# Matrix memory step of a decoder layer: prompt state products move from the request loop to the change of heads, numerators and denominators from the change of heads into the request loop, keys and values get a second buffer

## The chip, the cores and the metric

One core of one Trainium2 chip. The metric is the device time of one execution in microseconds (us). The kernel before takes 1699.43 us, the median of 3 runs (1693.66 to 1702.66).

## The reference, cut to what matters

One inference step of a two-layer decoder: 256 prompt tokens and 8 sample requests of 4 tokens each go through the same weights, in float32. Layer 0 mixes tokens with an mLSTM (matrix memory) block, layer 1 with a gated MLP; each layer ends in a hierarchical mixture of experts. The change lies in layer 0's mixer, which has 4 heads of 512 elements. For one head of one request, with the chunk's queries `q`, keys `k` and values `v`:

```python
s = q @ k.T * exp(log_d - m_t)                          # scores, decayed and masked
num = s @ v + inter * (q @ c_prev)                      # numerators
den = sum(s) + inter * (q @ n_prev)                     # denominators
h = num / maximum(abs(den), exp(-m_t))                  # the mixer's rows
wk = w * k
c_new = decay * c_prev + wk.T @ v                       # 512 x 512 state, an output
n_new = decay * n_prev + sum(wk)                        # normaliser, an output
```

The prompt starts from a zero state, so its `c_new` is only the product `wk.T @ v`. The 8 sample requests bring a state of 512 x 512 float32 (1 MB) for each head, which is read from memory, used in `q @ c_prev`, updated and written back: 32 MB in and 32 MB out.

## The kernel before, in words

The engines' programs are written by hand and meet at semaphores; each engine runs its instructions in the order written. Up to line 897 come the input norm, the up projection, the convolution, queries, keys, values and gates. Then the matrix memory stage runs `for h in range(H)` on TensorE (lines 901 to 995), ScalarE (578 to 635) and VectorE (1364 to 1442). Afterwards come the z projection (`dense("z", ...)`, line 1012), the down projection (1016) and the first mixture of experts.

In one head TensorE does, in this order:

- the **change of heads**: it spreads the gates over the partitions (line 904), transposes the head's keys to rows of tokens (911), computes the values by token (`values_by_token`, 873), waits for the weighted keys `wk` (VectorE, 1369) and for the values `vtok` (ScalarE, 594), and spreads the sample requests' keys and values over partitions in four products (923). ScalarE copies each of the four to bfloat16 (602) and VectorE splits it into two bfloat16 parts (`parts`, 1389 to 1392), which are the operands `wk8` and `v8` of the state updates.
- the **request loop**, `for b in range(NB)` over 8 requests: it waits for the request's 1 MB state; four products of the queries with it (974), which pile up in bank 4; four products that form the update of the state (983) in banks 5, 6, 1 and 2, each waiting until VectorE has used that bank's last one. VectorE then scales the state and adds the update in four instructions (1427). Behind each request TensorE does one more piece of work, `between(b)`: the scores (879 to 885) behind request 0 (from the second head on; those of head 0 come earlier), the four tiles of the prompt's state (929) behind requests 1 to 4, the prompt's normaliser (949) behind 5, the samples' normaliser (954) behind 6, and the prompt's numerators and the column sums for its denominators (959 to 964) behind 7. Behind request 0 VectorE makes the parts 2 and 3 and turns the scores into weights `stw` (1400, 1407).
- the **end of the head**: VectorE updates the samples' normaliser (1435) and forms the prompt's reciprocal denominators `rden` (1412 to 1417) in a chain of five small instructions, for which TensorE waits (986); then TensorE sums the samples' denominators (987 to 990), adds up the samples' numerators (993, 994; the first needs ScalarE's copy `snum` of bank 4, line 625), and ScalarE scales the numerators into rows (631, 635). The next change of heads starts behind that.

Each tile of the prompt's state goes through ScalarE (610) into one of two buffers `cst` and out by a DMA that ScalarE issues (612); tile n waits for the store of tile n-2.

SyncE's queue moves the requests' states through a ring of six 1 MB places: for request q it waits for the update of q, issues the store of q, waits until the store of q-1 has landed and issues the load of q+5 into its place (318 to 327). The last steps load pages of the z weights instead. Behind the stage it waits for all numerators and for all stores of the prompt's state, loads the last z page, and then the pages of the down projection (331 to 339). GpSimd masks the gate weights (473 to 477) and moves the samples' normalisers in and out (479 to 482).

The lines that say how a head is laid out, on TensorE:

```python
                for b in range(NB):
                    pe.wait_ge(s(f"c_landed{q % 6}"), 16 * (q // 6 + 1))
                    # 4 products with the state, 4 products of the update
                    between(b)
                pe.wait_ge(s("rden"), 2 * h + 1)
```

Of the kernel before, what the change touches and what calls it, by code (L numbers as in the profile page):

```python
# [48 lines left out]
SCATTER = (3, 6, 7)  # L49
TOKROW = (3, 4, 5, 3)  # L50
# [19 lines left out]
def build(nc, A, O):  # L70

    with ExitStack() as ctx:
# [95 lines left out]
        vtok = at(high, 6144, 3, DH)  # L168
        wk = at(high, 7680, 3, DH)
# [99 lines left out]

        def rows_of(j):  # L270

            return xtk[:, j, :] if j < 2 else xts
# [5 lines left out]
        def _(sp):  # L278
# [224 lines left out]
        def _(act):  # L503
# [74 lines left out]
            for h in range(H):  # L578
# [3 lines left out]
                if h > 0:  # L582
                    act.wait_ge(s("stw"), 3 * h)
                act.activation(ew[:, 0:256], B[0][:, 0:256], ACT.Exp, scale=-1.0, bias=tm[:, 0, h:h + 1]) \
# [4 lines left out]
                               bias=tm[0:NS, 2, h:h + 1]).then_inc(s("e_ready"), 1)  # L589
                act.wait_ge(s("v_mm"), h + 1)  # L590
                if h > 0:
                    act.wait_ge(s("num_mm"), 2 * h)
                for j, (_, n) in enumerate(TOK):
                    act.activation(vtok[0:n, j, :], B[4 + j][0:n, :], ACT.Copy).then_inc(s("vtok"), 1)

                for n in range(4):
                    act.wait_ge(s("spread_mm"), 4 * h + n + 1)
                    if n < 2 and h > 0:
                        act.wait_ge(s("parts"), 8 * h)
                    elif n >= 2:  # L600
                        act.wait_ge(s("parts"), 8 * h + 2 * (n - 1))
                    act.activation(y16[:, n % 2, :], B[SPREAD[n]][:, :], ACT.Copy).then_inc(s("y1"), 1)

                def prompt_state_out(i):

                    n = MH * h + i
                    act.wait_ge(s("cp_mm"), n + 1)
                    if n >= 2:
                        act.wait_ge(s(f"cp_stored{i % 2}"), 16 * (n // 2))
                    act.activation(cst[:, i % 2, :], B[(0, 7)[i % 2]][:, :], ACT.Copy).then_inc(s("cp_out"), 1)  # L610
                    act.wait_ge(s("cp_out"), n + 1)
                    act.dma_start(O["C_p"][0, 0, h, 128 * i:128 * i + 128, :], cst[:, i % 2, :]) \
                        .then_inc(s(f"cp_stored{i % 2}"), 16)

                prompt_state_out(0)
                prompt_state_out(1)
                prompt_state_out(2)
                prompt_state_out(3)
# [3 lines left out]
                act.activation(nst[:], B[0][0:1, :], ACT.Copy).then_inc(s("np_out"), 1)  # L622

                act.wait_ge(s("c_mm"), 32 * (h + 1))
                act.activation(snum, B[4][:, :], ACT.Copy).then_inc(s("snum"), 1)
                act.wait_ge(s("np_out"), h + 1)
                act.dma_start(O["n_p"][0, :, h, :], nst[:]).then_inc(s("np_stored"), 16)

                act.wait_ge(s("rden"), 2 * h + 1)
                for j in range(2):  # L630
                    act.activation(hhp[h][:, j, :], B[1 + j][:, :], ACT.Copy, scale=rden[:, j:j + 1]) \
                        .then_inc(s("hh"), 1)
                act.wait_ge(s("num_mm"), 2 * h + 2)
                act.wait_ge(s("rden"), 2 * h + 2)
# [90 lines left out]
        def _(pe):  # L725
# [141 lines left out]
            def values_by_token(h):  # L867

                for j, (t0, t) in enumerate(TOK):
                    for i in range(MH):  # L870
                        m = MH * h + i
                        lhs = xe[:, m, 3 + t0:3 + t0 + t] if j < 2 else xms[:, m, :]
                        ins = mm(B[4 + j][0:t, 128 * i:128 * i + 128], lhs, bd[:, 2, m, :], start=True, stop=True)
                ins.then_inc(s("v_mm"), 1)
# [26 lines left out]
            for h in range(H):  # L901
                if h > 0:
                    pe.wait_ge(s("np_out"), h)
                mm(B[0][:, 0:NT + 8 + NS], ident[0:4, h:h + 1].to_broadcast([4, P]), catA[:, :],
                   start=True, stop=True).then_inc(s("bc_mm"), 1)
                if h > 0:
                    pe.wait_ge(s("hh"), 3 * h - 1)
                    pe.wait_ge(s("rden"), 2 * h)
# [4 lines left out]
                if h > 0:  # L913
                    pe.wait_ge(s("c_new"), 32 * h)
                    pe.wait_ge(s("hh"), 3 * h)
                    values_by_token(h)
                    pe.wait_ge(s("ns_out"), h)

                pe.wait_ge(s("wk"), 3 * h + 3)
                pe.wait_ge(s("vtok"), 3 * h + 3)  # L920
                pe.wait_ge(s("e_ready"), 3 * h + 3)
                for n in range(4):
                    mm(B[SPREAD[n]][:, :], spread[0:NS, n // 2, :], (wk, vtok)[n % 2][0:NS, 2, :],  # L923
                       start=True, stop=True).then_inc(s("spread_mm"), 1)

                def prompt_state(i, bank):

                    for j in range(2):
                        ins = mm(B[bank][:, :], wk[:, j, 128 * i:128 * i + 128], vtok[:, j, :],  # L929
                                 start=(j == 0), stop=(j == 1))  # L930
                    ins.then_inc(s("cp_mm"), 1)

                def between(b):

                    if b == 0 and h > 0:
                        scores(h)
                    elif b == 1:
                        pe.wait_ge(s("parts"), 8 * h + 7)
                        prompt_state(0, 0)
                    elif b == 2:  # L940
                        pe.wait_ge(s("stw"), 3 * h + 3)
                        prompt_state(1, 7)
                    elif b in (3, 4):
                        pe.wait_ge(s("cp_out"), MH * h + b - 2)
                        prompt_state(b - 1, (0, 7)[b - 3])
                    elif b == 5:
                        pe.wait_ge(s("cp_out"), MH * h + 3)
                        for j in range(2):
                            ins = mm(B[0][0:1, :], ones[:, 0:1], wk[:, j, :], start=(j == 0), stop=(j == 1))
                        ins.then_inc(s("np_mm"), 1)  # L950
                    elif b == 6:

                        pe.wait_ge(s("cp_out"), MH * h + 4)
                        mm(B[7][0:NB, :], bmask[0:NS, 0:NB], wk[0:NS, 2, :], start=True, stop=True) \
                            .then_inc(s("ns_mm"), 1)
                    elif b == 7:

                        pe.wait_ge(s("c_new"), 32 * h + 28)
                        mm(B[1][:, :], stw[:, 0:128], vtok[:, 0, :], start=True, stop=True)
                        mm(B[2][:, :], stw[:, 128:256], vtok[:, 0, :], start=True, stop=False)  # L960
                        mm(B[2][:, :], stw[:, 256:384], vtok[:, 1, :], start=False, stop=True)
                        mm(B[3][:, 0:1], stw[:, 0:128], ones[:, 0:1], start=True, stop=True)
                        mm(B[3][:, 1:2], stw[:, 128:256], ones[:, 0:1], start=True, stop=False)
                        mm(B[3][:, 1:2], stw[:, 256:384], ones[:, 0:1], start=False, stop=True) \
                            .then_inc(s("num_mm"), 1)

                pe.wait_ge(s("qz"), 2 * h + 1)
                for b in range(NB):  # L970
# [14 lines left out]
                    between(b)  # L985
                pe.wait_ge(s("rden"), 2 * h + 1)
                mm(B[3][0:NS, 2:3], stw[0:NS, 384:416], ones[0:NS, 0:1], start=True, stop=False)
                pe.wait_ge(s("qz"), 2 * h + 2)
                for i in range(MH):
                    mm(B[3][0:NS, 2:3], ew[:, 32 * i:32 * i + 32], ones[:, 0:1], start=False, stop=(i == MH - 1))  # L990
# [3 lines left out]
                mm(B[4][0:NS, :], stw[0:NS, 384:416], vtok[0:NS, 2, :], start=False, stop=True) \  # L994
                    .then_inc(s("num_mm"), 1)

            pe.wait_ge(s("hh"), 3 * H)
            pe.wait_ge(s("c_new"), 32 * H)
            pe.wait_ge(s("np_out"), H)
            pe.wait_ge(s("ns_out"), H)  # L1000
# [784 lines left out]
```

## Time and profile before

| what | value |
|---|---|
| median of 3 runs | 1699.43 us |
| the profiled execution's own time | 1700.31 us |
| its span (first to last instruction) | 1698.6 us |
| mean granted TensorE clock | 0.892 of full speed |
| TensorE matmul, busy | 1401.0 us (82%) |
| VectorE, ScalarE, GpSimd, busy | 545.8, 186.0, 30.7 us |
| DMA moved | 532.82 MB, mean 314 GB/s |

The matrix memory stage lies between 150 and 391 us of the span. A granted clock of 1.00 is 2.4 GHz, 0.50 is 1.2 GHz; a stretch with a value between them had both. In timeline rows the columns are start, duration, engine, line, instruction, operand tiles (out<-in), shapes, the number of records in a row of the same kind, and in brackets the idle time before it and the instruction that ended it. A float32 product is two records, a transpose or a bfloat16 product one.

### The profile page before, as it was taken

What the parts mean: (1) busy time and instruction counts of PE and PEld (TensorE: products, weight loads), DVE (VectorE), ACT (ScalarE), POOL (GpSimd) and SP (SyncE); (2) the same over time, 40 slices, a digit from 0 to 9 for tenths busy, and PEclk for the clock granted to TensorE, in tenths of its full rate; (3) what the DMA queues carried; (4) which work ended last, traced back from release to release, by engine and by line L of the source; (5) the groups of instructions that cost most, each with busy time, mean ns of one, the idle gap of its engine ahead of it and who ended that gap; (6) DMA issues with size and microseconds to landing.
All of it is one profiled execution on the core that took longest, in us unless ns stands there. A gap on an engine that the chain in (4) does not pass through costs nothing.

```text
span 1698.6 us, 18668 instructions
## 1 busy us (share of the span) xinstructions
PE 1401.0 (82%) x7663; PEld 787.2 (46%) x7663; DVE 545.8 (32%) x1239; ACT 186.0 (11%) x416; POOL 30.7 (2%) x66
## 2 busy tenths in 40 slices
PE   6997998999999985686668689999998559666767
PEld 4764244336666542243233257777654224323324
DVE  4634664674322222022022223461232102202222
ACT  0233111112002000000000031210200000000001
POOL 2101000000000000000000000000000000000000
PEclk9997776888999998797798899999999889879879
DMA  6320867979483699999999995536379999999994
GB/s 200 112 87 7 307 243 281 368 273 342 131 359 126 254 423 429 428 428 428 429 428 429 429 400 190 177 106 248 140 294 427 428 427 427 429 429 429 428 428 204
DMA packets 101341, 532.82 MB, mean 314 GB/s; under 512 B 6409, under 2 KB 24009, under 8 KB 76365
## 3 DMA queue, kind: packets, MB, share of 16 engines
q1 hardware_dynamic: 97472, 526.25, 76.6%
q10 hardware_dynamic: 3360, 5.09, 1.0%
q8 instruction: 44, 0.72, 0.2%
q0 software_dynamic: 448, 0.62, 0.2%
q14 instruction: 17, 0.14, 0.0%
HBM read 492.45 MB, written 39.49 MB: 313 GB/s over the span
## 4 chain that ended last, share of the span: by engine, by line
PE 62%; DMA 28%; DVE 5%; issue 2%; ACT 2%; SPq 1%; DVEq 0%; ACTq 0%
DMA arena<-in_moe_w_up 26%; PE bank L789 23%; PE bank L1076 10%; PE bank L1098 5%; PE bank L1056 3%; PE bank L1111 3%; PE bank L974 2%; PE bank L923 2%; PE bank L929 1%; PE bank L983 1%; PE bank L1084 1%; SPq L368 1%; DVE arena L1427 1%; PE bank L731 1%; DMA arena<-in_state_mlstm_C 1%
## 5 line engine op out<-in xcount | busy, mean ns | idle before, releaser
L1076 PE MATMUL bank<-arena,hT 128*32 128x512 f32 x2048 | 267.3, 681 | 189.5 <-DMA arena<-in_moe_w_up 178.1
L789 PE MATMUL bank<-hT,arena 128*128 128x288 f32 x1024 | 258.4, 414 | 6.1 <-DVE hT L1256 4.6
L1076 PEld LDWEIGHTS bank<-arena,hT 128*32 128x32 f32 x2048 | 75.8, 123 | 367.3 <-issue 366.9
L789 PEld LDWEIGHTS bank<-hT,arena 128*128 128x128 f32 x1024 | 196.6, 193 | 62.3 <-issue 5.1
L1589 DVE TENSOR_TENSOR arena<-arena,bank 64x512 f32<-64x512 f32 x32 | 22.1, 692 | 527.2 <-ACT arena L672 527.2
L1056 PE MATMUL bank<-arena 128*128 128x128 f32 (+1 forms) x864 | 153.8, 308 | 1.2 <-DVE arena L1564 0.9
L1098 PE MATMUL bank<-arena 128*32 128x512 f32 x1024 | 131.6, 660 | 21.2 <-DVE arena L1593 21.2
L1056 PEld LDWEIGHTS bank<-arena 128*128 128x128 f32 (+1 forms) x864 | 117.3, 187 | 48.7 <-issue 14.4
L789 PE MATMUL bank<-arena 128*128 128x288 f32 x512 | 129.1, 411 | 0.0
L789 PEld LDWEIGHTS bank<-arena 128*128 128x128 f32 x512 | 96.9, 191 | 31.2 <-issue 3.5
L672 ACT ACTIVATE arena<-bank 64x512 f32<-64x512 f32 x32 | 18.8, 588 | 752.1 <-PE bank L1076 752.1
L1427 DVE SCALAR_TENSOR_TENSOR arena<-arena,bank 128x512 f32<-128x512 f32 x128 | 87.1, 743 | 31.5 <-PE bank L983 31.5
L1098 PEld LDWEIGHTS bank<-arena 128*32 128x32 f32 x1024 | 39.3, 119 | 89.0 <-issue 89.0
L1111 PE MATMUL bank<-arena 128*128 128x288 f32 x256 | 70.1, 418 | 5.5 <-DVE xT L1622 3.9
L1582 DVE TENSOR_TENSOR hT<-bank,gpk 128x512 f32<-128x512 f32 x36 | 24.9, 691 | 133.2 <-PE bank L1056 133.2
L1111 PEld LDWEIGHTS bank<-arena 128*128 128x128 f32 x256 | 46.1, 189 | 35.7 <-issue 15.1
L1622 DVE TENSOR_TENSOR xT<-xT,bank 128x288 f32<-128x288 f32 x128 | 55.6, 453 | 16.6 <-PE bank L1111 12.4
L1084 PE MATMUL bank<-ident,arena 64*128 64x64 f32 x256 | 35.7, 280 | 24.0 <-DVE arena L1589 22.9
L1084 PEld LDWEIGHTS bank<-ident,arena 64*128 64x128 f32 x256 | 31.2, 189 | 44.2 <-DVE arena L1589 37.4
L974 PE MATMUL bank<-arena 128*32 128x512 f32 x256 | 42.4, 687 | 0.5 <-DMA arena<-in_state_mlstm_C 0.5
L983 PE MATMUL bank<-arena 32*128 32x512 bf16 x128 | 38.7, 416 | 3.6 <-DVE arena L1427 3.6
L1668 DVE TENSOR_TENSOR arena<-bank,arena 128x288 f32<-128x288 f32 x32 | 14.6, 456 | 70.0 <-PE bank L789 70.0
(339 smaller groups left out, 1082.8 us busy)
## 6 DMA issues: line engine op xcount, KB each, us to landing
arena<-in_moe_w_gate SPq DMA_DIRECT2D x64, 2048.0 KB, 29.9
arena<-in_moe_w_up SPq DMA_DIRECT2D x64, 2048.0 KB, 31.9
arena<-in_moe_w_down SPq DMA_DIRECT2D x64, 2048.0 KB, 24.6
arena<-in_state_mlstm_C SPq DMA_DIRECT2D x32, 1024.0 KB, 8.3
out_C_s<-arena SPq DMA_DIRECT2D x32, 1024.0 KB, 10.2
arena<-in_mlstm_w_up SPq DMA_DIRECT2D x8, 2048.0 KB, 10.2
arena<-in_cmlp_w_in SPq DMA_DIRECT2D x8, 2048.0 KB, 17.7
arena<-in_mlstm_w_down SPq DMA_DIRECT2D x4, 2048.0 KB, 18.5
```

Source lines behind the costliest of these rows:

```text
L789: ins = mm(B[m % 4][:, 0:NT], w[:, k, 128 * i:128 * i + 128], rhs(k), start=(k == 0), stop=(k == kt - 1))
L923: mm(B[SPREAD[n]][:, :], spread[0:NS, n // 2, :], (wk, vtok)[n % 2][0:NS, 2, :], start=True, stop=True).then_inc(s("spread_mm"), 1)
L974: mm(B[4][NS * i:NS * i + NS, :], qz[:, i, NS * b:NS * b + NS], cview(q)[:, i, :], start=(b == 0), stop=(b == NB - 1), skip_group_check=True)
L983: mm(B[UPD[n]][:, :], wk8[g:g + 32, b // 4, 128 * i:128 * i + 128], v8[g:g + 32, b // 4, :], start=True, stop=True).then_inc(s("c_mm"), 1)
L1056: ins = mm(B[6 + k // 4][:, QUAD * (k % 4):QUAD * (k % 4) + QUAD], rows_of(j)[:, 128 * k:128 * k + 128], sel[0:t, buf, j, :], start=(j == ...
L1076: ins = mm(B[j][CAP * i:CAP * i + CAP, :], xq[h][:, k, CAP * e:CAP * e + CAP], w[i][:, k, :], start=(k == 0), stop=(k == KD - 1), skip_gro ...
L1084: ins = mm(B[2][:, 256 * j + 64 * f:256 * j + 64 * f + 64], sg[64:P, j, 128 * f:128 * f + 128], ident[64:P, 64:P], start=True, stop=True)
L1098: ins = mm(B[4 + c][r:r + CAP, :], hxT[:, j, 64 * f + CAP * e:64 * f + CAP * e + CAP], w[e][:, f, 512 * c:512 * c + 512], start=(f == 0), ...
L1111: mm(B[SCATTER[m % 3]][:, 0:NT], ysb[:, m // 4, 128 * (m % 4):128 * (m % 4) + 128], wpair[:, buf, m // 4, :], start=True, stop=True).then_ ...
L1427: stt(c, c, decb[:, h, b:b + 1], B[UPD[MH * b + i]][:, :], ALU.mult, ALU.add).then_inc(s("c_new"), 1)
L1582: tt(xq[buf][:, 4 * c:4 * c + 4, :], B[6 + c][:, :].rearrange("p (k c) -> p k c", k=4), gpk[:, L, 4 * c:4 * c + 4].unsqueeze(2).to_broadca ...
L1622: tt(xT[:, m, :], xT[:, m, :], B[SCATTER[m % 3]][:, 0:NT], ALU.add).then_inc(s("moe_add"), 1)
```

## The change

The state products of the prompt leave the request loop. Tile 0 is computed behind the next head's keys, tile 1 behind the samples' numerators, tile 2 between the two pairs of spread products and tile 3 behind them; for the last head tiles 1 to 3 are computed behind the first three tiles of the z projection. All use bank 7. The prompt's numerators (now in banks 0 and 7) and all column sums for denominators, the samples' too, move from the end of the head to the place behind request 2; VectorE forms all denominators at once behind the update of request 3 and updates the samples' normaliser behind that of request 6. The gates, keys and values of the next head are computed before the samples' numerators of this one. `wk` and `vtok` exist twice, for even and odd heads. ScalarE's order follows. SyncE loads the last z page before it waits for the stores of the prompt's state.

```diff
+VALUES = ((5, 6, 4), (5, 6, 0))
@@ tiles
-        vtok = at(high, 6144, 3, DH)
-        wk = at(high, 7680, 3, DH)
+        vtoks = [at(high, 6144, 3, DH), at(arena, after + 5632, 2, DH)]
+        wks = [at(high, 7680, 3, DH), at(arena, after + 6656, 3, DH)]
+        vts = [vtoks[0][0:NS, 2, :], arena[0:NS, 15872:15872 + DH]]
@@ SyncE
-            sp.wait_ge(s("num_mm"), 2 * H)
+            sp.wait_ge(s("nums_mm"), H)
+            sp.wait_ge(s("cv_stored"), 32)
+            load_z(3)
             for i in range(2):
                 sp.wait_ge(s(f"cp_stored{i}"), 16 * 8)
-            sp.wait_ge(s("cv_stored"), 32)
-            load_z(3)
@@ ScalarE
+            weights(0)
+            values_out(0)
+            for n in range(4):
+                first_parts(0, n)
+            for h in range(H):
+                act.wait_ge(s("rden"), h + 1)
+                for j in range(2):
+                    act.activation(hhp[h][:, j, :], B[(0, 7)[j]][:, :], ACT.Copy, scale=rden[:, j:j + 1]) \
+                        .then_inc(s("hh"), 1)
                 act.wait_ge(s("np_mm"), h + 1)
...
                 act.wait_ge(s("c_mm"), 32 * (h + 1))
                 act.activation(snum, B[4][:, :], ACT.Copy).then_inc(s("snum"), 1)
...
+                if h + 1 < H:
+                    weights(h + 1)
+                prompt_state_out(h, 0)
+                if h + 1 < H:
+                    values_out(h + 1)
+                act.wait_ge(s("nums_mm"), h + 1)
                 act.activation(hhs[h][0:NS], B[4][0:NS, :], ACT.Copy, scale=rden[0:NS, 2:3]).then_inc(s("hh"), 1)
+                if h + 1 < H:
+                    prompt_state_out(h, 1)
+                    first_parts(h + 1, 0)
+                    first_parts(h + 1, 1)
+                    prompt_state_out(h, 2)
+                    first_parts(h + 1, 2)
+                    first_parts(h + 1, 3)
+                    prompt_state_out(h, 3)
 
             for m in range(KI):
                 act.wait_ge(s("z_mm"), m + 1)
                 act.activation(zs[:, m, :], B[m % 4][:, 0:NT], ACT.Silu).then_inc(s("zs"), 1)
+                if m < 3:
+                    prompt_state_out(H - 1, m + 1)
@@ TensorE
+            def prompt_state(h, i):
+
+                if i == 0:
+                    pe.wait_ge(s("ns_out"), h + 1)
+                else:
+                    pe.wait_ge(s("cp_out"), MH * h + i)
+                for j in range(2):
+                    ins = mm(B[7][:, :], wks[h % 2][:, j, 128 * i:128 * i + 128], values_of(h, j),
+                             start=(j == 0), stop=(j == 1))
+                ins.then_inc(s("cp_mm"), 1)
+
+            def between(h, b):
+
+                if b == 0 and h > 0:
+                    pe.wait_ge(s("cp_out"), MH * h)
+                    scores(h)
+                elif b == 2:
+
+                    pe.wait_ge(s("parts"), 8 * h + 8)
+                    pe.wait_ge(s("stw"), 3 * h + 3)
+                    v0, v1 = values_of(h, 0), values_of(h, 1)
+                    mm(B[0][:, :], stw[:, 0:128], v0, start=True, stop=True)
+                    mm(B[7][:, :], stw[:, 128:256], v0, start=True, stop=False)
+                    mm(B[7][:, :], stw[:, 256:384], v1, start=False, stop=True)
...
+                    ins.then_inc(s("num_mm"), 1)
+                elif b == 5:
+                    pe.wait_ge(s("hh"), 3 * h + 2)
+                    for j in range(2):
+                        ins = mm(B[0][0:1, :], ones[:, 0:1], wks[h % 2][:, j, :], start=(j == 0), stop=(j == 1))
+                    ins.then_inc(s("np_mm"), 1)
+                elif b == 6:
+                    mm(B[7][0:NB, :], bmask[0:NS, 0:NB], wks[h % 2][0:NS, 2, :], start=True, stop=True) \
+                        .then_inc(s("ns_mm"), 1)
...
-                    between(b)
-                pe.wait_ge(s("rden"), 2 * h + 1)
...
+                    between(h, b)
+                if h + 1 < H:
+                    weights(h + 1)
+                    keys_by_token(h + 1)
+                prompt_state(h, 0)
+                if h + 1 < H:
+                    pe.wait_ge(s("c_new"), 32 * (h + 1))
+                    pe.wait_ge(s("e_ready"), 3 * (h + 2))
+                    values_by_token(h + 1)
 
                 pe.wait_ge(s("snum"), h + 1)
                 mm(B[4][0:NS, :], fold, snum, start=True, stop=False)
-                mm(B[4][0:NS, :], stw[0:NS, 384:416], vtok[0:NS, 2, :], start=False, stop=True) \
-                    .then_inc(s("num_mm"), 1)
...
+                mm(B[4][0:NS, :], stw[0:NS, 384:416], vts[h % 2], start=False, stop=True) \
+                    .then_inc(s("nums_mm"), 1)
+                if h + 1 < H:
+                    prompt_state(h, 1)
+                    spread_rows(h + 1, 0)
+                    prompt_state(h, 2)
+                    spread_rows(h + 1, 2)
+                    prompt_state(h, 3)
...
+            def behind_z(m):
+
+                if m < 3:
+                    prompt_state(H - 1, m + 1)
+                if m >= ZLAG:
+                    hidden(m - ZLAG)
@@ VectorE
-                if h > 0:
-                    dve.wait_ge(s("num_mm"), 2 * h)
+                if h > 1:
+                    dve.wait_ge(s("cp_mm"), MH * (h - 1))
...
+                def denominators():
+                    dve.wait_ge(s("num_mm"), h + 1)
+                    for j, (_, n) in enumerate(TOK):
+                        ts(dden[0:n, j:j + 1], B[3][0:n, j:j + 1], -1.0, None, ALU.mult).then_inc(s("dden"), 1)
...
+                    dve.reciprocal(rden[:, 0:2], dden[:, 0:2])
+                    dve.reciprocal(rden[0:NS, 2:3], dden[0:NS, 2:3]).then_inc(s("rden"), 1)
...
                         scores_and_normaliser()
...
+                    elif b == 3:
+                        denominators()
+                    elif b == 6:
+                        sample_normaliser()
```

## Rows read from the trace of the kernel before

**Rows 1.** Stretches of TensorE: length, busy (records), clock, DMA share, GB/s.
```profile
167.14:201.02 33.88, 32.37 (x119) 0.80 0.69 249
201.02:228.30 27.28, 24.30 (x74) 0.63 0.80 308
228.30:262.33 34.03, 32.60 (x144) 0.90 0.80 281
262.33:289.61 27.28, 24.30 (x73) 0.63 0.80 305
289.61:323.10 33.49, 32.59 (x143) 0.90 0.80 282
323.10:346.53 23.43, 20.45 (x74) 0.73 0.94 361
346.53:380.56 34.03, 33.13 (x144) 0.88 0.79 276
380.56:391.17 10.61, 8.03 (x28) 0.72 1.02 353
```

**Rows 2.** TensorE in order of time, in the changes of heads.
```profile
282.63 7.05 PE L923 MATMUL bank<-arena 32*128 32x512 f32 x8 [1.84 <-ACT arena L594]
...
323.10 1.51 PE L959 MATMUL bank<-arena 128*128 128x512 f32 x2
...
329.35 0.22 PE L987 MATMUL bank<-ones,arena 32*32 32x1 f32 x2 [1.14 <-DVE small L1417]
...
332.69 1.46 PE L904 MATMUL bank<-arena,ident 4*128 4x328 f32 x2
...
334.08 2.82 PE L911 MATMUL bank<-ident,arena 128*128 128x128 f32 x12
336.69 3.27 PE L873 MATMUL bank<-arena 128*128 128x128 f32 x24
341.80 4.80 PE L923 MATMUL bank<-arena 32*128 32x512 f32 x8 [1.84 <-ACT arena L594]
```

**Rows 3.** TensorE in order of time, in the request loop of head 2.
```profile
301.74 1.06 PE L974 MATMUL bank<-arena 128*32 128x512 f32 x8
302.73 1.03 PE L983 MATMUL bank<-arena 32*128 32x512 bf16 x4
303.70 1.98 PE L929 MATMUL bank<-arena 128*128 128x512 f32 x4
...
315.32 1.45 PE L949 MATMUL bank<-arena,ones 128*1 128x512 f32 x3
...
322.13 0.39 PE L983 MATMUL bank<-arena 32*128 32x512 bf16 x1 [0.63 <-DVE arena L1427]
```

**Rows 4.** VectorE in order of time, head 2.
```profile
292.19 2.72 DVE L1427 SCALAR_TENSOR_TENSOR arena<-arena,bank 128x512 f32<-128x512 f32 x4 [2.94 <-PE bank L983]
294.83 0.74 DVE L1389 SCALAR_TENSOR_TENSOR arena<-arena,bank 128x512 f32<-128x512 bf16 x1
...
300.04 2.72 DVE L1427 SCALAR_TENSOR_TENSOR arena<-arena,bank 128x512 f32<-128x512 f32 x4
...
307.03 2.72 DVE L1427 SCALAR_TENSOR_TENSOR arena<-arena,bank 128x512 f32<-128x512 f32 x4 [1.15 <-PE bank L983]
...
323.96 0.73 DVE L1435 SCALAR_TENSOR_TENSOR arena<-arena,bank 8x512 f32<-8x512 f32 x1
```

**Rows 5.** Stretches of TensorE chosen for the clock; columns as in rows 1.
```profile
160.00:174.50 14.50, 14.48 (x32) 0.50 0.08 30
...
201.00:204.00 3.00, 3.00 (x5) 0.50 1.05 409
...
334.10:337.20 3.10, 3.10 (x16) 0.50 1.05 404
```

**Rows 6.** The page: DMA issues, KB each, median us from issue to landing.
```profile
arena<-in_state_mlstm_C SPq DMA_DIRECT2D x32, 1024.0 KB, 8.3
...
out_C_p<-arena ACTq DMA_DIRECT2D x16, 256.0 KB, 6.0
```

More of the change, by code:

```diff
@@ L268, in sample_view, with values_of @@
             return t[:, XS:XE].rearrange("p (b x) -> p b x", x=7)
+        def values_of(h, j):
+            return vtoks[h % 2][:, j, :] if j < 2 else vts[h % 2]
         def rows_of(j):
@@ L576, in _, with weights @@
             act.wait_ge(s("tm"), 10)
-            for h in range(H):
+            def weights(h):
                 act.wait_ge(s("bc_mm"), h + 1)
@@ L589, in _, with values_out @@
                                bias=tm[0:NS, 2, h:h + 1]).then_inc(s("e_ready"), 1)
+            def values_out(h):
                 act.wait_ge(s("v_mm"), h + 1)
-                if h > 0:
-                    act.wait_ge(s("num_mm"), 2 * h)
                 for j, (_, n) in enumerate(TOK):
[L594 to L602, printed above, removed]
@@ L615, in _, with first_parts @@
[L615 to L618, printed above, removed]
+                    act.activation(values_of(h, j)[0:n], B[VALUES[h > 0][j]][0:n, :], ACT.Copy).then_inc(s("vtok"), 1)
+            def first_parts(h, n):
+                act.wait_ge(s("spread_mm"), 4 * h + n + 1)
+                if n < 2 and h > 0:
+                    act.wait_ge(s("parts"), 8 * h)
+                elif n >= 2:
+                    act.wait_ge(s("parts"), 8 * h + 2 * (n - 1))
+                act.activation(y16[:, n % 2, :], B[SPREAD[n]][:, :], ACT.Copy).then_inc(s("y1"), 1)
@@ L900, in _, with weights @@
             pe.wait_ge(s("masks"), 2)
-            for h in range(H):
+            def weights(h):
                 if h > 0:
@@ L912, in _, with spread_rows @@
                 ins.then_inc(s("k_mm"), 1)
+            def spread_rows(h, first):
+                if first == 0:
+                    pe.wait_ge(s("wk"), 3 * h + 3)
+                    pe.wait_ge(s("vtok"), 3 * h + 3)
+                for n in (first, first + 1):
+                    mm(B[SPREAD[n]][:, :], spread[0:NS, n // 2, :], (wks[h % 2][0:NS, 2, :], vts[h % 2])[n % 2],
+                       start=True, stop=True).then_inc(s("spread_mm"), 1)
+            def prompt_state(h, i):
[7 more added lines that the diff above has]
+                ins.then_inc(s("cp_mm"), 1)
@@ L913, in _ @@
+            weights(0)
+            keys_by_token(0)
+            spread_rows(0, 0)
+            spread_rows(0, 2)
+            for h in range(H):
+                pe.wait_ge(s("qz"), 2 * h + 1)
                 if h > 0:
-                    pe.wait_ge(s("c_new"), 32 * h)
                     pe.wait_ge(s("hh"), 3 * h)
[L916 to L964, printed above, removed]
-                            .then_inc(s("num_mm"), 1)
@@ L1004, in hidden @@
                 pe.wait_ge(s("hn"), 3 * h + 3)
+                if m == 0:
+                    pe.wait_ge(s("c_new"), 32 * H)
                 if m >= 2:
@@ L1010, in hidden, with before_z @@
                 ins.then_inc(s("hn_tr"), 1)
+            def behind_z(m):
[3 more added lines that the diff above has]
+                    hidden(m - ZLAG)
+            def before_z(k):
+                if k == 0:
+                    pe.wait_ge(s("parts"), 8 * H)
+                    pe.wait_ge(s("rden"), H)
             dense("z", 4, 4, 512, KD, lambda k: hT[:, k, :], "z_mm", lambda m: pe.wait_ge(s("zs"), m + 1),
-                  after=lambda m: hidden(m - ZLAG) if m >= ZLAG else None)
+                  first=before_z, after=behind_z)
             for m in range(KI - ZLAG, KI):
```

85 lines of the change are left out of this document (37 added, 48 removed).

## The prediction

> **What bounds the kernel now.** I cut the stage into its request loops and its changes of heads, from the first state product of a head to its last update product and on to the next head [rows 1]. The four loops take 33.9, 34.0, 33.5 and 34.0 us, the three changes 27.3, 27.3 and 23.4, the end behind the last loop 10.6. TensorE is busy in 32 to 33 us of a loop and in all but 3 of a change, so its order of work is the path. In the changes it works at a mean clock of 0.63 to 0.73. The DMA engines' share is about 0.80 over loop and change together: 49 us of a period of 61, so they have slack, but not without end.
>
> Inside a loop two engines alternate. One request costs TensorE 1.0 us for the state products, 1.0 for the update products and 1.95 for a tile of the prompt's state, about 3.9 together [rows 3]; VectorE's four updates take 2.7, behind which it waits 1.15 for TensorE [rows 4]. So the tiles cost time behind requests 2 to 4. Behind request 1 they do not: VectorE is then busy for 5.2 us with parts and score weights (294.83 to 300.04) and TensorE would otherwise wait for it. In a change TensorE runs numerators and sums (323.10 to 328.2, 5.1 us, largely at the low clock), waits 1.14 for the denominators, adds the samples' numerators, spreads gates, transposes keys (2.8), computes values (3.3), waits 1.84 for their copy and does the spread products (7.05 at the low clock) [rows 2].
>
> **The change, the loop.** Removed: four tiles, 7.9 us of TensorE. Added behind request 2: the numerators with their sums, 5.1 us, plus 0.5 for the samples' sums. Moved to VectorE's path: the denominators (TensorE's wait for the five old instructions is 1.14 [rows 2]; eight in place of five give 1.1 to 1.8, I take 1.3) and the samples' normaliser, 0.73 [rows 4]. Walk heads 1 to 3 from the first state product at 0: VectorE starts at 1.4, ends request 0 at 4.1, parts and weights at 9.3, request 1 at 12.0. TensorE has nothing from about 8 (request 0: 2, scores: 3, request 1: 2, state products of request 2: 1); it waits for request 1's updates one by one and is through with request 2 at 12.4. Numerators and sums last until 18.0. Only then come request 3's products, and VectorE, idle since 14.7, starts it at 19.3: a wait of 4.6 us that is new. Request 3 ends at 22.0, denominators 23.3, requests 4 and 5 at 26.0 and 28.7. TensorE has waited for them and does the normaliser product from 26.3: 1.9 at the high clock (two products of the width of those in rows 3), 3.8 at the low, 3.2 taken; state products 1.5 (1.0 to 1.9). VectorE starts request 6 at 31.4, ends at 34.1, normaliser 34.8; the last update product falls at 36.6. Against the loops of rows 1 that is +2.6, +3.1, +2.6. Head 0 starts at the low clock, 1.2 later at the first update, so 37.9 and +4.0. **Loops: +12.3.**
>
> **The change of heads.** Gates spread and keys transposed at the low clock, 1.46 and 2.82; tile 0, partly low, 2.85 (1.95 to 3.9); values 3.0 (a little under the 3.27 of rows 2, which began low); samples' numerators 2.0 (two products, priced as a tile); three tiles 5.9; spread products at the high clock half of 7.05, 3.5. Sum 21.6. Waits that go: 1.14 for the denominators, 1.84 for the values' copy, which now lies under the numerators and tile 1. Keys by VectorE, `parts` 0 and 1 and GpSimd's masks lie under TensorE's tiles; their cover is the tiles, without which the old waits would be back. Against 27.3, 27.3, 23.4: **-13.2.** What is queued behind new waits: ScalarE's copy and store of a tile sit between the spread copies, so a late store would delay the parts and, by bank 7, the scores. The store of tile 1 has about 7 us before tile 3's copy needs its buffer; stores land in 6.0 [rows 6]. I cost it at nothing; were it 2 late, +2 a change. The four store issues a head and the one of the normaliser stay on ScalarE's queue, which idles. SyncE's order changes only behind the stage: the z page earlier, the down pages behind the last tile's store, long before their use; nothing.
>
> **The end.** Tile 0 and the samples' numerators, 3.0 + 3.5, replace 10.6: **-4.1.** Tiles 1 to 3 go into the z stage, which TensorE fills: **+5.9**, their copies hidden.
>
> Sum: 12.3 - 13.2 - 4.1 + 5.9 = +0.9 us. The profiled execution took 1700.3, 0.9 above the median, so it would become 1701.2 and the median **1700.3**: no change that can be told (about 0.5%, 8.5 us, is what a measurement here can tell).
>
> **The clock decides.** In the loops before, the clock is high from the first tiles on and falls at the end, behind short waits for VectorE (0.63 and then about 0.3 [rows 3]); in 201 to 204 it is low though DMA and TensorE are both busy [rows 5]. From 160.0 to 174.5 TensorE is busy throughout with spread, state and update products and stays low; it rose only behind the tiles. At 334.1 to 337.2, low, it did transposes, then rose [rows 5, 2]. So I expect low in the numerators and around requests 5 and 6, where TensorE waits for VectorE, and a rise in the transposes or tile 0.
> The Trainium skill speaks against this change here: its page "TensorE: Matmul & The Clock Gate", section "A second HAM failure mode: psum-queue depth-cycling", says that frequent short idle times of TensorE between groups of matmuls make the clock swing between its levels. The trace agrees: the longest wait ahead of the fall was 0.63 us. The same page, section "HAM oscillation — how this bites in real kernels", lays the fall at long gaps such as a wait for a DMA; by that alone the clock would hold in the new loop, the first rival below.
>
> **Rivals.** *The clock holds (faster).* For it: during requests 5 and 6 before, without tiles, it stayed high until the waits came. Against: the waits now come at nearly every request. The normaliser product and request 6's state products cost 1.9 and 1.0, so the loop ends 1.9 earlier, four times 7.6; a change begun high takes 18.5, three times 3.1; with the end some 18.5 in all: 1682. With the numerators high too (4.1 for 5.6) 1676. Half of it gives 1691.
> *The clock stays low to the end of the loop and through tile 0 (slower).* Place: requests 5 to 7 with normaliser products. Then a request costs TensorE 1.9 + 1.9, more than VectorE's 2.7. Normaliser products 3.8 and 1.9 and state products 1.9 twice move the end from 36.6 to 39.9, four times 13.2, and about 1.5 in each change: +18, 1718. It decides if the normaliser product (one output row) does not lift the clock; nothing in rows 5 says it does. Half of it, 1709, is the point where slower begins.
> *The ring binds.* If loop and change shrank to 50 us, the DMAs' 49 us would be the bound; loads take 8.3 [rows 6], and request 7's, issued behind request 2's update, has some 15. So it costs nothing unless the first rival holds, whose gain it would then cap.
> *The stores of the tiles bind* a change, 2 each: 1706.
>
> **Numbers.** Forecast 0.45, its own range 1691 to 1709; clock holds 0.28; clock stays low 0.22; ring or stores 0.05. The range 1680 to 1716 takes in most of the two clock rivals. Faster by over 0.5% (below 1691): 0.31, most of the first rival and the lower edge of the forecast; same 0.43; slower (above 1708) 0.26.
>
> **What would show it.** Loops of 36 to 38 us from first state product to last update product, with VectorE idle 4 to 5 us ahead of request 3 and TensorE idle some 3 us ahead of the numerators; changes of 21 to 22; an end of 6 to 7; a z stage 6 longer. The low clock in numerators and behind request 5. Wrong: loops under 34 or over 39; changes over 24 or under 19; a wait of TensorE on a tile's copy or store, or on a state's landing.

## The result, and the profile after

The changed kernel takes 1691.43 us (median of 13 runs, 1689.75 to 1692.93) against 1697.83 us for the kernel before (13 runs, 1693.66 to 1702.66): ratio 0.996, 95% interval 0.9949 to 0.9971. It is faster by 6.4 us, 0.4%, where I had forecast +0.9. The profiled execution of the changed kernel took 1690.29 us, near the fast end of its runs, that of before 1700.31, slower than 9 of its 13 runs, so the two traces are 10 us apart and not 6.

The same stretches of TensorE as in [rows 1], now of the kernel after (length, busy and records, granted clock, DMA share, GB/s): a request loop and a change of heads in turn, then the end behind the last loop and the z stage. The last line is the z stage of the kernel before.

```profile
166.82:203.32 36.50, 32.87 (x124) 0.68 0.71 256
203.32:223.03 19.71, 19.71 (x67) 0.91 0.98 367
223.03:258.13 35.10, 29.74 (x148) 0.90 0.85 290
258.13:277.84 19.71, 19.71 (x68) 0.91 1.02 385
277.84:312.83 34.99, 29.74 (x148) 0.90 0.86 298
312.83:334.24 21.41, 21.41 (x68) 0.84 0.92 356
334.24:370.21 35.97, 31.14 (x149) 0.86 0.82 284
...
370.38:375.88 5.50, 5.50 (x9) 0.69 1.03 358
375.88:446.76 70.88, 70.88 (x288) 1.00 0.63 217
...
391.17:458.96 67.79, 67.79 (x274) 0.97 0.62 210
```

The changes are full of work and went from a clock of 0.63, 0.63 and 0.73 to 0.91, 0.91 and 0.84. The loops grew, though they hold less work: TensorE is busy for 29.7 us of 35.1 in head 1. The z stage, with three tiles more in it, took 70.9 us in place of 67.8. From the first state product to the end of the z stage TensorE runs the same products in both kernels. Summed over these lines and those of [rows 1], it is busy 275.6 us before and 260.7 after: the same work took 14.9 us less, while the idle time grew by 2.8.

TensorE in order of time in head 1 of the kernel after: its wait ahead of request 2's update products, the numerators, request 7 and the change of heads. The last two lines are tile 0 in the changes behind head 0 and behind head 2. Columns as in [rows 2].

```profile
233.18 0.38 PE L1015 MATMUL bank<-arena 32*128 32x512 bf16 x1 [2.11 <-DVE arena L1492]
...
235.68 2.08 PE L973 MATMUL bank<-arena 128*128 128x512 f32 x2
237.55 1.92 PE L974 MATMUL bank<-arena 128*128 128x512 f32 x2
239.26 1.91 PE L975 MATMUL bank<-arena 128*128 128x512 f32 x2
...
250.30 1.45 PE L988 MATMUL bank<-arena,ones 128*1 128x512 f32 x3
...
257.47 0.38 PE L1015 MATMUL bank<-arena 32*128 32x512 bf16 x1 [0.99 <-DVE arena L1492]
...
258.13 1.11 PE L930 MATMUL bank<-arena,ident 4*128 4x328 f32 x2
259.17 2.82 PE L940 MATMUL bank<-ident,arena 128*128 128x128 f32 x12
261.78 1.96 PE L959 MATMUL bank<-arena 128*128 128x512 f32 x4
263.58 2.94 PE L897 MATMUL bank<-arena 128*128 128x128 f32 x24
...
206.79 2.15 PE L959 MATMUL bank<-arena 128*128 128x512 f32 x4
...
316.58 3.57 PE L959 MATMUL bank<-arena 128*128 128x512 f32 x4
```

VectorE in the same loop (its first line holds the updates of requests 1 and 2): it waits 5.94 us ahead of request 3's updates (243.66) and only 0.83 ahead of request 6's (253.39).

```profile
232.38 5.35 DVE L1492 SCALAR_TENSOR_TENSOR arena<-arena,bank 128x512 f32<-128x512 f32 x8
243.66 2.72 DVE L1492 SCALAR_TENSOR_TENSOR arena<-arena,bank 128x512 f32<-128x512 f32 x4 [5.94 <-PE bank L1015]
...
253.39 2.72 DVE L1492 SCALAR_TENSOR_TENSOR arena<-arena,bank 128x512 f32<-128x512 f32 x4 [0.83 <-PE bank L1015]
```

The waits of TensorE's products over the stage (engine and line, what they waited for, us in total, times, longest) did not shrink. Before:

```profile
PE bank L923 <- ACT arena L594: 5.5, 3, 1.8
PE bank L987 <- DVE small L1417: 4.6, 4, 1.1
PE bank L983 <- DVE arena L1427: 3.6, 8, 0.6
PE bank L923 <- DVE arena L1369: 2.3, 1, 2.3
```

After:

```profile
PE bank L1015 <- DVE arena L1492: 18.7, 33, 2.1
PE bank L949 <- DVE arena L1422: 2.2, 1, 2.2
```

These are 16.0 us before, 18.5 with three short waits that are not shown, and 20.9 after. The removed waits came back inside the loop, as waits of update products for VectorE. What differs for the better is the clock at which the work between them runs. That was the question for the experiments: is the gain the clock, and is the new order worth anything without it?

### The profile page after: what moved, and what is told of

The parts are those of the page before. It is cut to its first block, busy times and chain, and to the rows that moved or that the text cites. A ratio compares the mean times of both kernels' runs of the same rounds, so it can differ in the third digit from the quotient of the medians.

```text
span 1688.5 us, 18668 instructions
## 1 busy us (share of the span) xinstructions
PE 1388.7 (82%) x7663; PEld 776.9 (46%) x7663; DVE 542.0 (32%) x1239; ACT 186.1 (11%) x416; POOL 31.1 (2%) x66
## 4 chain that ended last, share of the span: by engine, by line
PE 59%; DMA 27%; DVE 9%; issue 2%; ACT 1%; SPq 1%; DVEq 0%; ACTq 0%
DMA arena<-in_moe_w_up 27%; PE bank L813 23%; PE bank L1129 10%; PE bank L1151 5%; DVE arena L1492 3%; PE bank L1109 3%; PE bank L1164 3%; PE bank L959 2%; PE bank L1137 1%; PE bank L949 1%; SPq L374 1%; PE bank L1006 1%; PE bank L755 1%; PE bank L1015 1%; PE bank L940 1%
## 5 line engine op out<-in xcount | busy, mean ns | idle before, releaser
L1129 PE MATMUL bank<-arena,hT 128*32 128x512 f32 x2048 | 271.0, 689 | 188.5 <-DMA arena<-in_moe_w_up 175.8
L1151 PE MATMUL bank<-arena 128*32 128x512 f32 x1024 | 130.2, 653 | 21.6 <-DVE arena L1651 20.6
L1015 PE MATMUL bank<-arena 32*128 32x512 bf16 x128 | 44.4, 422 | 19.1 <-DVE arena L1492 18.7
L1015 PEld LDWEIGHTS bank<-arena 32*128 32x128 bf16 x128 | 10.3, 95 | 69.7 <-DVE arena L1492 49.7
```

Of the source, the lines that this page charges most:

```text
L1015: mm(B[UPD[n]][:, :], wk8[g:g + 32, b // 4, 128 * i:128 * i + 128], v8[g:g + 32, b // 4, :], start=True, stop=True).then_inc(s("c_mm"), 1)
L1129: ins = mm(B[j][CAP * i:CAP * i + CAP, :], xq[h][:, k, CAP * e:CAP * e + CAP], w[i][:, k, :], start=(k == 0), stop=(k == KD - 1), skip_gro ...
L1151: ins = mm(B[4 + c][r:r + CAP, :], hxT[:, j, 64 * f + CAP * e:64 * f + CAP * e + CAP], w[e][:, f, 512 * c:512 * c + 512], start=(f == 0), ...
```

## Experiments

All ratios are to the kernel before, run beside the experiment on the same chip. "Unused products" are bfloat16 matmuls of constants into a free bank, whose result nobody reads.

**The changed kernel again.**

> The changed kernel once more, as the control for the three kernels beside it. Both theories: about 0.996 of the kernel before (the runs so far gave 1691.4 against 1697.8 us).

1692.20 us, 0.9953 (0.994 to 0.9965). It is the control of the next three. Its trace has the same loops and changes within 0.2 us; the 2.7 us by which that execution was slower lie almost all ahead of the stage, which begins at 169.25 in place of 166.82. The experiments behind these three had no changed kernel beside them and are set against it by their ratios.

**The old order, its waits at the end of a head filled.**

```diff
+                        if n == 30:
+                            pe.wait_ge(s("np_out"), h + 1)
+                            fill(3)
...
+                fill(5)
                 pe.wait_ge(s("rden"), 2 * h + 1)
...
+                pe.wait_ge(s("e_ready"), 3 * h + 3)
+                fill(8 if h > 0 else 5)
                 pe.wait_ge(s("wk"), 3 * h + 3)
```

> The kernel before with unused bfloat16 products (128x512, bank 0) in the three places where TensorE waits at the end of a head: behind the second update product of request 7 (3), ahead of the wait for the denominators (5) and ahead of the wait for the values' copy (8; 5 for head 0). Theory A, the gain of the change comes from TensorE working through the change of heads at the high clock: here the changes take 19 to 22 us instead of 27.3, 27.3, 23.4 with the old order kept, and the kernel is 12 to 22 us faster than before. Theory B, the gain comes from the two waits of 1.14 and 1.84 us that the new order removes, three times (9 us), and from running less in sequence: here the waits stay, only filled, and the time is that of before within 3 us.

1673.84 us, 0.9846 (0.9833 to 0.9858): 25 us faster, four times the gain of the change, with no product moved and no dependency removed. Two changes of heads of this kernel (columns as above):

```profile
198.36:216.22 17.86, 17.65 (x86) 0.97 1.05 404
250.85:268.25 17.40, 17.20 (x85) 1.00 1.03 375
```

They took 27.3 before at a clock of 0.63. Theory A holds, beyond its range; B is out.

**The changed kernel, its wait ahead of request 2's update filled.**

```diff
+                    if b == 2:
+                        pe.wait_ge(s("parts"), 8 * h + 8)
+                        fill(6)
                     for i in range(MH):
```

> The changed kernel with six unused bfloat16 products in TensorE's wait ahead of request 2's update products. Theory A: the numerators, now 5.1 us for three products in heads 1 and 2, run at the high clock in 3 us; they stand on VectorE's path ahead of request 3, so each head gains 1.5 to 2 us, 5 to 8 us in all. Theory B: no gain, within 2 us of the changed kernel, or a loss of 1 to 2 us if the products delay the update.

1687.57 us, 0.9936 (0.9923 to 0.9949), 4.6 below its control, with overlapping intervals: just under what theory A gave, and theory B's 2 us are not clearly excluded. In head 1 the numerators still began low (236.52, first product 2.08 us), as the fillers had to wait for `parts` and left 0.4 us open on each side. They then rose (the third product 1.02), but the products of request 5 and the normaliser product ran low instead (update products 1.99, normaliser product 2.72 for three records), as they had not in that head of the changed kernel.

**The numerators taken apart over requests 2, 3 and 4.**

```diff
                     mm(B[0][:, :], stw[:, 0:128], v0, start=True, stop=True)
+                elif b == 3:
                     mm(B[7][:, :], stw[:, 128:256], v0, start=True, stop=False)
                     mm(B[7][:, :], stw[:, 256:384], v1, start=False, stop=True)
+                elif b == 4:
                     mm(B[3][:, 0:1], stw[:, 0:128], ones[:, 0:1], start=True, stop=True)
...
-                    elif b == 3:
+                    elif b == 4:
                         denominators()
```

> The changed kernel with the numerators taken apart: the first product behind request 2, the other two behind request 3, the column sums behind request 4, and VectorE's denominators behind request 4. Theory A (what the new loop pays for is numerators in one block ahead of request 3, for which VectorE waits 4 to 5 us): the wait shrinks to about 2 in two places, each head gains 2 to 3 us, 8 to 12 us in all. Rival: the loop is held by TensorE's sum of work at a low clock, the wait reappears ahead of request 6, and the time is that of the changed kernel within 3 us.

1689.19 us, 0.994 (0.9927 to 0.9953), 3.0 below its control, with overlapping intervals: the rival. VectorE's waits in head 1:

```profile
240.38 2.73 DVE L1495 SCALAR_TENSOR_TENSOR arena<-arena,bank 128x512 f32<-128x512 f32 x4 [1.81 <-PE bank L1018]
244.25 2.72 DVE L1495 SCALAR_TENSOR_TENSOR arena<-arena,bank 128x512 f32<-128x512 f32 x4 [1.15 <-PE bank L1018]
...
254.04 2.72 DVE L1495 SCALAR_TENSOR_TENSOR arena<-arena,bank 128x512 f32<-128x512 f32 x4 [3.52 <-PE bank L1018]
```

5.94 ahead of request 3 became 1.81 there and 1.15 ahead of request 4, and 0.83 ahead of request 6 became 3.52: of the 3.0 us saved, 2.7 came back.

**Both orders with more waits filled.** In both, twelve and nine products run while the gates are formed and ten ahead of head 0's spread. The old order keeps the fillers of its first experiment; the changed kernel gets nine ahead of request 2's update, one ahead of each of request 5's and five in request 7:

```diff
+            fill(12, 1)
             pe.wait_ge(s("gates_dve"), 2)
...
+                        if b == 5 or n == 30:
+                            pe.wait_ge(s("rden"), h + 1)
+                            fill(1 if b == 5 else 5, 3)
```

> The kernel before with the unused products of before_fill and more of them in TensorE's waits at the start of the stage (ahead of the gates' rows 12, ahead of the exponentials' wait 9, ahead of head 0's spread 10), so that head 0 begins high as well. Theory A (a low clock is what the stage pays for): 3 to 8 us below before_fill's 1673.8. Rival: head 0's first requests are held by VectorE, and nothing moves (within 2 us).

> The changed kernel with unused products in all of TensorE's waits: the three at the start of the stage, nine ahead of request 2's update products, one ahead of each of request 5's and five in request 7. Theory A1 (at a high clock the two orders are about equal: the new one saves waits in the change of heads and gives them back to VectorE's wait for the numerators): 1670 to 1677. Theory A2 (at a high clock the new order is the better one by its removed waits, 9 us): 6 to 10 us below before_hot. Theory A3 (the new order costs more than it saves once the clock is high): 4 us or more above before_hot.

The old order: 1670.76 us, 0.9823 (0.98 to 0.9846). The new: 1670.16 us, 0.9824 (0.9802 to 0.9846). From the first state product to the z stage the granted clock is 0.94 and 0.96, against 0.79 before and 0.85 in the changed kernel; so it is not high throughout, and the old order still has unfilled waits of 0.6 to 1.3 us ahead of each loop's first update product. At this clock the medians are 0.6 us apart, less than the runs of the old order scatter (4.7), which is theory A1; the 9 us of theory A2 are out. Together with the busy time above, the change's own 6 us are thus clock. What the new order gives back is visible: in head 1, with the numerators high, VectorE still waits for their block. A second loss is there that nobody foresaw: TensorE stands still for 2.28 us ahead of the z stage, for which the profile shows no cause. So "equal" holds for these two kernels and not for the order of work alone.

```profile
230.84 2.73 DVE L1509 SCALAR_TENSOR_TENSOR arena<-arena,bank 128x512 f32<-128x512 f32 x4 [2.88 <-PE bank L1032]
...
353.82 5.81 PE L813 MATMUL bank<-hT,arena 128*128 128x288 f32 x16 [2.28 <-issue]
```

**The numerators apart on top of that.** This kernel also lacks the unused products of request 5.

> after_hot with the numerators taken apart as in after_split (and without the unused products of request 5). If VectorE's wait for the block of numerators is what the new order gives back, this is 4 to 8 us below after_hot. If that wait only moves on to a later request, as it did in after_split, it is within 2 us.

1679.92 us, 0.9891 (0.9861 to 0.992): 10 us slower than with the block, neither of the two outcomes. Its six runs lie in two groups, three at 1675 and three at 1684 to 1687, and the trace is of one at 1675.49; what made the slower three is not shown. In head 2 of that trace the denominators, one request later, now hold up the normaliser product, and the clock fell around it (the product 2.53 us for three records in place of 1.45). How much of that comes from the split and how much from the missing fillers was not separated.

```profile
292.03 2.53 PE L1000 MATMUL bank<-arena,ones 128*1 128x512 f32 x3 [1.29 <-ACT arena L632]
```

**The tiles cut to 8 columns.** In the next two the prompt's state products compute 8 of their 512 columns; the stores stay. Most of the prompt's output state is not computed. A tile then still takes TensorE 0.54 us at the high clock and 0.95 at the low one (start to start), so 16 tiles give back some 22 us at the high clock, an estimate from 1.91 less 0.54 each, and not the 30 that I wrote before the runs. One unused product ahead of the first scores is new in both.

```diff
-                    ins = mm(B[7][:, :], wks[h % 2][:, j, 128 * i:128 * i + 128], values_of(h, j),
+                    ins = mm(B[7][:, 0:8], wks[h % 2][:, j, 128 * i:128 * i + 128], values_of(h, j)[:, 0:8],
```

> The changed kernel without the prompt's state products (8 of 512 columns kept, and their stores as before). Each tile costs TensorE 1.9 us and stands on its path in the changes and in the z stage: the three changes lose 4 tiles each and the z stage 3, 30 us at the high clock. If the tiles also hold the clock up in the changes, less is gained, 18 to 25 us. If they lay beside something else that ends later (stores, ScalarE's copies), under 12 us.

> The kernel before without the prompt's state products (8 of 512 columns kept, and their stores). Without them in the new places the changed kernel became 11 to 12 us faster for 30 us of products, and its spread products fell to the low clock. In the old places, theory A: a tile behind requests 2 to 4 lengthens the request by VectorE's wait of 1.15 us, so 12 of those 14 us at most can be won, but the loop loses the work that lifts its clock, and state and update products at the low clock take 3.8 us a request: the kernel comes out the same or slower, 0 to 12 us. Rival, the tiles simply cost their time: 10 to 14 us faster.

So cut, the changed kernel takes 1680.27 us, 0.9887 (0.9861 to 0.9913), 11 to 12 us less. The change of heads, as TensorE ran it:

```profile
212.77 0.61 PE L961 MATMUL bank<-arena 128*128 128x8 f32 x4
213.31 2.28 PE L951 MATMUL bank<-arena 32*128 32x512 f32 x4
215.51 1.02 PE L961 MATMUL bank<-arena 128*128 128x8 f32 x4
216.47 3.78 PE L951 MATMUL bank<-arena 32*128 32x512 f32 x4
```

Two spread products take 1.98 us with the full tiles between them and up to 3.78 with the cut ones: the work that was taken out had kept the clock up. The kernel before with its tiles cut takes 1705.56 us, 1.0036 (1.0018 to 1.0055): 6 us **slower** for less work. There the loop also ran into the DMAs, which the forecast had as a rival only if loop and change together shrank to 50 us; here they take 58.5:

```profile
315.46 1.94 PE L976 MATMUL bank<-arena 128*32 128x512 f32 x8 [3.91 <-DMA arena<-in_state_mlstm_C]
```

TensorE waits 8.5 us for states in this trace, against 0.5 before. The trace is of an execution of 1701.05 us, one of the faster ones. From the first state product to the z stage TensorE is busy 10.5 us less than before, where the estimate was 22, at a clock of 0.73 in place of 0.79, and idle 7.9 us more; the stage is 2.5 us shorter. So cutting the tiles in the old places gained nothing (by the estimate half of the work taken out was lost to the clock and a third to waits for states), while it gained 12 us in the new places. Where the slower runs lose their time, up to 1710 us, no trace shows.

**The normaliser product cut to 8 columns** (most of the prompt's normaliser is not computed).

```diff
-                        ins = mm(B[0][0:1, :], ones[:, 0:1], wks[h % 2][:, j, :], start=(j == 0), stop=(j == 1))
+                        ins = mm(B[0][0:1, 0:8], ones[:, 0:1], wks[h % 2][:, j, 0:8], start=(j == 0), stop=(j == 1))
```

> The changed kernel with the prompt's normaliser product behind request 5 cut to 8 of its 512 columns (1.9 us less of TensorE in each head). If that product is what keeps or lifts the clock in requests 5 to 7, as the blind forecast held open, the update products of requests 6 and 7 and the transposes are at the low clock, the loops stay at 35 to 36 us or grow and the kernel is as before the cut or up to 8 us slower. If it does not matter to the clock, each loop is 1 to 2 us shorter and the kernel 4 to 8 us faster.

1695.17 us, 0.9974 (0.9961 to 0.9986): 7.6 us less of TensorE's work, and some 3 us slower than the changed kernel, though the intervals overlap a little. Behind request 5 of head 1:

```profile
252.71 1.86 PE L1015 MATMUL bank<-arena 32*128 32x512 bf16 x4
254.50 1.87 PE L991 MATMUL bank<-arena,bmask 32*8 32x512 f32 x2
256.30 1.94 PE L1006 MATMUL bank<-arena 128*32 128x512 f32 x8
```

In the changed kernel these take 1.03, 1.02 and 1.07, and head 2 shows the same (update products 1.88 in place of 1.03). So in heads 1 and 2 it is this product, with one output row, that keeps the clock up through requests 6 and 7.

**Two numerator products ahead of request 2's update.** They need the score weights, which are ready while TensorE waits for VectorE anyway.

```diff
+                    if b == 2:
+                        pe.wait_ge(s("parts"), 8 * h + 8)
+                        pe.wait_ge(s("stw"), 3 * h + 3)
+                        mm(B[0][:, :], stw[:, 0:128], values_of(h, 0), start=True, stop=True)
+                        mm(B[7][:, :], stw[:, 128:256], values_of(h, 0), start=True, stop=False)
                     for i in range(MH):
```

> The changed kernel with the first two numerator products moved ahead of request 2's update products, into the 2.1 us in which TensorE waits there. If VectorE's wait for the block of numerators is what the new order gives back, that wait shrinks from 4 to 5 us to about 2, the clock stays higher, and the kernel is 8 to 14 us faster than the changed one. If the time comes back at request 6, as in after_split, 2 to 4 us.

1680.76 us, 0.9885 (0.986 to 0.991): 11 us below the changed kernel, with no unused product, and the intervals are apart. VectorE's 5.94 us became 1.16, TensorE's wait fell to 1.00, and the numerators run at the high clock:

```profile
232.82 1.10 PE L1010 MATMUL bank<-arena 128*128 128x512 f32 x2 [1.00 <-DVE arena L1454]
233.75 1.02 PE L1011 MATMUL bank<-arena 128*128 128x512 f32 x2
...
236.21 1.13 PE L971 MATMUL bank<-arena 128*128 128x512 f32 x2
```

Part of it comes back ahead of request 6 (2.53).

> The same on top of after_hot (five unused products ahead of the two numerator products in place of nine). With the clock high throughout, VectorE's wait ahead of request 3 falls from about 3.5 to 1.5 us: 5 to 9 us below after_hot's 1670. If the DMAs' round trip binds by then, under 3 us, and TensorE waits for a state's landing.

With the fillers: 1666.99 us, 0.9808 (0.9782 to 0.9833), the fastest kernel of the study, 1.9% below the one before. Against 1670.16 it gained 3.2 us, less than expected, though VectorE's wait fell from 2.88 to 1.16; TensorE waited only 0.2 us for a state, so the DMA explanation I had written down is not shown. The two ran on different chips and their intervals overlap, so this last gain is not shown either.

## Why the prediction was wrong

The terms, forecast against the two traces:

| term | forecast | measured |
|---|---|---|
| four loops | +12.3 | +7.1 |
| three changes of heads | -13.2 | -17.2 |
| end behind the last loop | -4.1 | -5.1 |
| z stage | +5.9 | +3.1 |
| sum | +0.9 | -12.1 (2 come back later) |

**The order of work was read right.** TensorE starved ahead of request 2 (2.11 us and the three short waits), VectorE ahead of request 3, the changes without a gap, no late store, no bound by the ring. The waits removed in the changes came back in the loops, as forecast: the stage's waits went from 18.5 to 20.9 us.

**The step that failed is the clock in two terms**, "low in the numerators and around requests 5 and 6" and the start of a change at the low clock. The numerators were low, as said, and their block cost more than I took (VectorE waited 5.94 in head 1, not 4.6). But in heads 1 and 2 the clock stayed high through requests 5 to 7, where I had put the normaliser product at 3.2 and the state products at 1.5: together they took 2.7 (250.30 to 252.97), not 4.7, and VectorE's wait ahead of request 6 was 0.83 instead of 2.7. With denominators of 0.9 in place of 1.3, loops of 35.1 and 35.0 instead of 36.6 follow. Heads 0 and 3 did fall (normaliser 2.72 us for three records in head 0) and still rose before the end of the loop. So all three changes began with part of the gates' product at the high level (0.92, 1.11 and 1.20 us, not 1.46). In the first two only the rest of it and the transposes were low (2.82), and tile 0 took 2.15 and 1.96, not 2.85: 19.7 instead of 21.6. The third took 21.4, with a tile 0 of 3.57. This is the rival "the clock holds" in part: it held in two heads of four behind the numerators. I had given its full form 0.28 and a time of 1682, and half of it 1691, which is what was measured. The forecast itself, no change that can be told, was wrong: the gain is clear of the noise. I had written that nothing in the rows said that the normaliser product lifts the clock; the narrow product shows that it holds it.

**The z stage and the end** were mis-sized, mostly for the same reason. Three tiles cost 5.2 us in the z stage, not 5.9. But before, the stage began low behind the wait of 1.4 us for ScalarE, and after, it ran at 1.00 throughout, which is worth the other 2.1. At the end the samples' numerators took 2.5 us, not 3.5.

**Short waits and transposes.** Three places in each head where TensorE waits for another engine, none for over 2.3 us, filled with unused products, brought 25 us. The Trainium skill's page "TensorE: Matmul & The Clock Gate", section "A second HAM failure mode: psum-queue depth-cycling", says that frequent short idle times between groups of matmuls make the clock swing and cost throughput; the trace agrees. The Trainium skill's same page, section "Part 4: PE-mode transpose", says that transposes do not count as busy for the clock in the same way. Here a low stretch of nothing but gates and transposes ended in a rise: behind head 1 of the changed kernel the transposes took 2.82 us, as at the low clock, and the tile behind them ran high from its start (1.96). For these transposes of float32 the measurement decides against that sentence, as far as the 1.1 us of gates' product ahead of them leave it open.

**What stays open.** Why heads 0 and 3 fell behind request 4 and heads 1 and 2 did not, with the same waits of 0.2 to 0.3 us, was not tried. It is no accident of one run: in the second trace of the changed kernel the same two heads fell (normaliser products 2.67 and 2.35 us for three records), in head 0 some 4 us later in the loop. Nor is it shown why the kernel before scatters over 9 us and the changed one over 3.

## What to carry to other kernels

Read a stretch's granted clock before pricing what moves in it: a product that keeps TensorE at work between waits can be free or worth more than its time, and removing it can gain nothing. When a change removes waits of TensorE, try the old order with those waits filled first; here it gave four times the change's gain in a few lines. Work that needs an operand which is ready early belongs ahead of the instruction that waits, not behind it: the two numerator products moved by one place gained 11 us.

## What the runs showed that I had not expected

- Cutting 16 tiles of 1.9 us to 8 columns gained 12 us in one place and nothing in the other: there the kernel became 0.4% slower (1.0018 to 1.0055), with 8.5 us of waits for states in its trace.
- In heads 1 and 2 a float32 product with a single output row kept the clock high behind it; 8 columns in place of 512 let it fall.
- At the high clock (the old order with its waits filled) twelve transposes take 1.50 us instead of 2.82, and the four spread products 3.7 instead of 7.05.
